# Hybrid attention and recurrence block: the final norm's weights loaded and spread at the start, and the residual's identity product in two halves

**Profile.** One profiled execution on the slowest core, in us unless ns is written; L12 is line 12 of the kernel. 1 busy time (PEld: TensorE's weight loads), 2 busy tenths in 40 slices (PEclk: granted clock), 3 DMA queues, 4 the chain that ended last, 5 costly groups with the idle time before them and its releaser, 6 DMA issues.

```text
span 198.7 us, 2475 instructions; the slowest of 8 cores (196.6 to 198.7 us)
## 1 busy us (share of the span) xinstructions
PE 179.1 (90%) x962; PEld 96.3 (48%) x962; DVE 79.1 (40%) x156; ACT 74.2 (37%) x129; POOL 27.1 (14%) x64
## 2 busy tenths in 40 slices
PE   8599999999999899997999889990999999998681
PEld 8478778997376343234643323320223335762220
DVE  1187767798322999679971311001001010110102
ACT  2276922317998997998120101300101000400001
POOL 6022002244901233011110000100000000000000
PEclk9969999999999999999999999997579999999999
DMA  6999999999999999999999999999999999999911
GB/s 128 162 373 309 333 338 333 340 336 346 338 328 341 346 350 326 350 343 341 331 340 323 305 345 346 348 336 341 343 348 340 345 346 335 350 341 338 282 51 53
DMA packets 9376, 62.34 MB, mean 314 GB/s; under 512 B 1170, under 2 KB 1298, under 8 KB 2324
## 3 DMA queue, kind: packets, MB, share of 16 engines
q1 hardware_dynamic: 9364, 62.19, 94.0%
HBM read 61.92 MB, written 0.26 MB: 313 GB/s over the span
## 4 chain that ended last, share of the span: by engine, by line
PE 46%; DMA 37%; ACT 6%; DVE 4%; SPq 3%; issue 1%; POOL 0%; DVEq 0%; ACTq 0%
DMA late<-in_wts 16%; DMA gf_rows<-in_gf 14%; PE ps L1109 10%; DMA raw<-in_wts 7%; PE ps L1252 7%; PE ps L1013 6%; PE ps L1079 5%; PE ps L1273 2%; PE ps L1092 2%; PE ps L1204 2%; PE ps L1093 2%; PE ps L1091 2%; PE ps L1194 2%; SPq L414 1%; SPq L409 1%; PE ps L1121 1%
## 5 line engine op out<-in xcount | busy, mean ns | idle before, releaser
L1013 PE MATMUL ps<-x_hl,w_hi 128*128 128x512 f32 x64 | 20.4, 420 | 2.6 <-ACT w_hi L554 2.6
L1252 PE MATMUL ps<-late,mix 128*64 128x512 f32 (+1 forms) x128 | 18.4, 434 | 0.0
L1013 PEld LDWEIGHTS ps<-x_hl,w_hi 128*128 128x128 f32 x64 | 13.0, 205 | 5.5 <-issue 2.8
L1079 PE MATMUL ps<-xc,gw 128*128 128x512 f32 x32 | 15.1, 605 | 0.0
L1252 PEld LDWEIGHTS ps<-late,mix 128*64 128x64 f32 x128 | 8.4, 140 | 10.1 <-issue 9.9
L597 ACT ACTIVATE lru<-lru,dec 128x512 f32<-128x512 f32 x16 | 12.2, 818 | 0.0
L707 ACT ACTIVATE s_buf<-ps,st 128x512 f32<-128x512 f32 (+1 forms) x3 | 2.0, 652 | 27.3 <-PE ps L1252 27.2
L1013 PE MATMUL ps<-x_hl,w_lo 128*128 128x512 f32 x32 | 11.6, 398 | 0.1
L1109 PE MATMUL ps<-raw,xg 128*64 128x128 f32 (+2 forms) x88 | 11.0, 402 | 0.0
L593 ACT ACTIVATE lru<-ps,hb 128x512 f32<-128x512 f32 x16 | 10.4, 693 | 0.6 <-PE ps L1079 0.4
L977 DVE COPY mix<-ps 128x512 f32<-128x512 f32 (+1 forms) x2 | 1.3, 626 | 23.3 <-PE ps L1223 23.3
(11 more groups left out here) (212 smaller groups left out, 308.3 us busy)
## 6 DMA issues: line engine op xcount, KB each, us to landing
late<-in_wts SPq DMA_DIRECT2D x21, 1024.0 KB, 22.0
raw<-in_wts SPq DMA_DIRECT2D x19, 1024.0 KB, 20.7
lru<-in_wts SPq DMA_DIRECT2D x6, 1024.0 KB, 26.3
gw<-in_wts SPq DMA_DIRECT2D x2, 1024.0 KB, 26.0
xc<-in_wts SPq DMA_DIRECT2D x2, 1024.0 KB, 27.7
xs<-in_wts SPq DMA_DIRECT2D x2, 1024.0 KB, 27.6
small<-in_w_small SPq DMA_DIRECT2D x1, 1280.0 KB, 22.9
raw<-in_xT SPq DMA_DIRECT2D x2, 512.0 KB, 7.0
```

The lines of the kernel that those rows point to most:

```text
L1013: return mm(ps[:, n, :], unit(u, 2)[w][:, i, P * n:P * n + P], x_hl[:, k, x, :], start=start, stop=stop)
L1079: mm(ps[:, gate_bank(pair, part), :], gw[:, d, part, n, :], xc[:, n, :], start=True, stop=True).then_inc(gate_done, 1)
L1252: ins = mm(ps[OWN * side:OWN * side + OWN, bank, at:at + width], h2T[:, j // 2, j % 2, :], raw_slot(l)[:, col:col + width], start=not j, s ...
```

**Starting point.**

- three timed runs: 203.57, 210.76, 210.89 us
- profiled execution, slowest core (core 2): span 198.7 us
- PE / DVE / ACT / POOL busy: 90% / 40% / 37% / 14% of the span
- DMA: 62.34 MB, mean 314 GB/s
- chain that ended last: PE 46%, DMA 37% (of the span: load into `late` 16%, `gf_rows` 14%), ACT 6%, DVE 4%
- 16 warming products at the start: 0.98 to 7.51 us
- span and granted clock, cores 0 to 7: 196.6 to 198.7 us, 0.956 to 0.966

**Computes.**

```python
h = rmsnorm(x, norm1_g)                       # x: 1 x 512 x 1024, float32
proj = h @ w_in                               # q_a, kv_a, k_rope, lru_x, lru_y, gate logits
attn = mla_mixer(...) @ w_o_attn              # 8 heads, latent keys and values
rec = (gelu(lru_y) * rglru_bidir(...)) @ w_o_lru
merged = g_attn * attn + g_rec * rec          # sigmoid gates
x = x + merged @ w_out
h2 = rmsnorm(x, norm2_g)
x = x + (silu(h2 @ w_ffn_gate) * (h2 @ w_ffn_up)) @ w_ffn_down    # D_FF = 2816
return rmsnorm(x, final_g)
```

**Patch.** The transfer of the final norm's weights goes from SyncE, behind the 1st load of `FD0`, to ScalarE's queue as its first instruction. It lands in the tile `gate`, which is free at the start. TensorE does 11 warming products in place of 16 and then the product that spreads the weights, into PSUM bank 6; ScalarE copies the result into a tile of its own, ahead of `rstd_bc`, and TensorE waits for that copy before it writes bank 6 again. In the FFN the spreading product, its copy and two waits are gone, and the identity product of 128 rows by 128 columns is two products of 64 by 64, one for each half of the partitions.

```diff
--- before.py
+++ after.py
@@ -38,7 +38,7 @@
 C_LY, C_G = C_LX + W, C_LX + 2 * W
 
 
-WARM = 16
+WARM = 11
 
 DIAGONALS = ((0, 128, 0), (128, 128, 0), (128 + 64, 64, 0), (128, 64, -64), (256, 64, -64), (256 + 64, 64, -64))
 PRM = {}
@@ -198,7 +198,7 @@
         prm = sb("prm", [P, N_PRM])
         cst = sb("cst", [P, N_CST])
         eye = sb("eye", [P, 3 * P])
-        gf_rows = sb("gf_rows", [2, P + 512])
+        gf = sb("gf", [P, 512])
         ones = sb("ones", [P, P])
         st = sb("st", [P, 64])
         spw = sb("spw", [P, 6, 8])
@@ -210,7 +210,8 @@
         yt = gate[:, 1, 0:NB * OWN].rearrange("p (n w) -> p n w", n=NB)
         q_tok = gate[:, 0, :]
         q_tm, q_sq = gate[:, 0, 0:P], gate[:, 0, P:2 * P]
-        fin, f_gf, scratch, gf = (small[:, 512 * i:512 * i + 512] for i in range(4))
+        fin, f_gf, scratch = (small[:, 512 * i:512 * i + 512] for i in range(3))
+        gf_rows = gate[0:2, :, :].rearrange("p a n -> p (a n)")[:, 0:P + 512]
         ps = ctx.enter_context(nc.psum_tensor("ps", [P, 8, 512], F32))
 
         def par(name, i, n=1):
@@ -349,7 +350,7 @@
         B_OLAT, B_O = 1, 2
         B_X = 6
         B_OA, B_OL, B_MT, B_WO, B_X2T, B_SS2 = 0, 1, (5, 3), 4, (7, 6), 2
-        B_FG, B_FU, B_AT, B_DN, B_SSF, B_GF = (0, 3), (1, 6), (5, 7), 4, 2, 7
+        B_FG, B_FU, B_AT, B_DN, B_SSF, B_GF = (0, 3), (1, 6), (5, 7), 4, 2, 6
 
         def gate_bank(pair, part):
             return 2 * (pair % 2) + part
@@ -429,9 +430,6 @@
             sync.dma_start(small[:, 512:3072], w_small).then_inc(small_in, 16)
             for l in range(6, N_LOADS):
                 load(l)
-                if l == NATIVE_OF["FD0"][0]:
-
-                    sync.dma_start(gf_rows[:, :], gf_d).then_inc(gf_in, 16)
             sync.wait_ge(out_ready, 1)
             sync.dma_start(out[:, :], fin).then_inc(stored, 16)
             sync.wait_ge(stored, 16)
@@ -544,6 +542,7 @@
                 nc.scalar.activation(x_hl[:, k, 0, :], raw_slot(X_LOADS[k // 4])[:, SEQ * (k % 4):SEQ * (k % 4) + SEQ], ACT.Copy,
                                      scale=par("g1", k)).then_inc(x_high, 1)
 
+            act.dma_start(gf_rows, gf_d).then_inc(gf_in, 16)
             act.wait_ge(const_ready, 1)
             nc.scalar.activation(stat(FIRST), ones[:, 0:1], ACT.Copy)
             act.wait_ge(prm_in, 16)
@@ -568,6 +567,8 @@
                                      raw_slot(X_LOADS[i // 2])[:, 1024 * (i % 2):1024 * (i % 2) + 1024],
                                      ACT.Square).then_inc(sq_ready, 1)
             hi_next(1)
+            act.wait_ge(gf_done, 1)
+            nc.scalar.activation(gf[:, :], ps[:, B_GF, :], ACT.Copy).then_inc(gf_ready, 1)
             act.wait_ge(bc_done, 1)
             nc.scalar.activation(rstd_bc[:, :], ps[:, B_BC, :], ACT.Copy).then_inc(bc_ready, 1)
             hi_next(1)
@@ -697,9 +698,6 @@
 
             act.wait_ge(rd2_ready, 1)
             for c in range(LAST + 1):
-                if c == 1:
-                    act.wait_ge(gf_done, 1)
-                    nc.scalar.activation(gf, ps[:, B_GF, :], ACT.Copy).then_inc(gf_ready, 1)
                 width = CHUNKS[c]
                 native_done(act, f"FG{c}", -1)
                 if c >= 2:
@@ -983,7 +981,7 @@
 
             dve.wait_ge(gf_ready, 1)
             dve.wait_ge(ssf_ready, 1)
-            nc.vector.tensor_tensor(f_gf, ps[:, B_DN, :], gf, ALU.mult).then_inc(f_gf_ready, 1)
+            nc.vector.tensor_tensor(f_gf, ps[:, B_DN, :], gf[:, :], ALU.mult).then_inc(f_gf_ready, 1)
             dve.wait_ge(root_f, 1)
             nc.vector.reciprocal(stat(RF), stat(ROOT_F)).then_inc(rf_ready, 1)
             dve.wait_ge(f_gf_ready, 1)
@@ -1020,6 +1018,8 @@
             pe.wait_ge(const_ready, 1)
             for _ in range(WARM):
                 mm(ps[:, B_SS, 0:P], ones[:, :], ones[:, :], start=True, stop=True)
+            pe.wait_ge(gf_in, 16)
+            mm(ps[:, B_GF, :], gf_rows[:, 0:P], gf_rows[:, P:P + 512], start=True, stop=True).then_inc(gf_done, 1)
             for i in range(2):
                 pe.wait_ge(x_high, i + 1)
                 pe.wait_ge((first_half, w_half)[i], 1)
@@ -1057,6 +1057,7 @@
                     ins.then_inc(ss_done, 1)
                 if n == 2:
 
+                    pe.wait_ge(gf_ready, 1)
                     pe.wait_ge(eye_step, len(DIAGONALS) + 1)
                     pe.wait_ge(diag_ready, NT)
                     for t in range(NT):
@@ -1255,8 +1256,6 @@
 
             def features_turned(c):
                 pe.wait_ge(a_ready, c + 1)
-                if c == 1:
-                    pe.wait_ge(gf_ready, 1)
                 turned(a_tm[c % 2], B_AT[c % 2], 0, CHUNKS[c] // P).then_inc(aT_done, 1)
 
             def ffn_out(c, first=0, last=4):
@@ -1280,9 +1279,9 @@
             mm(ps[:, B_SS2, 0:1], dup, stat(SS2), start=True, stop=True).then_inc(ss2_done, 1)
             ffn_in(0, 0, 2, 4)
             ffn_in(0, 1)
-            pe.wait_ge(gf_in, 16)
-            mm(ps[:, B_DN, :], ident, x2, start=True, stop=False)
-            mm(ps[:, B_GF, :], gf_rows[:, 0:P], gf_rows[:, P:P + 512], start=True, stop=True).then_inc(gf_done, 1)
+            for side in range(2):
+                rows = slice(OWN * side, OWN * side + OWN)
+                mm(ps[rows, B_DN, :], ident[rows, rows], x2[rows, :], start=True, stop=False)
             for c in range(1, LAST + 1):
                 if c >= 2:
                     pe.wait_ge(a_ready, c - 1)
```

**Estimate beforehand.** The prediction took the weight stream to bound the kernel: 8 to 11 us of TensorE removed would become waits for loads, so 203.57 + 0.0, perhaps minus 0.3 us, gave 203.5 us, range 202.3 to 210.9 us.

**Effect.** The edit cost 2.9% of the run time.

| | median us | range us | runs |
|---|---|---|---|
| before | 210.89 | 203.57 to 212.62 | 5 |
| after | 209.37 | 209.11 to 209.64 | 5 |

The ratio on record is 1.0286, interval 1.0256 to 1.0316. That ratio can't be read without one fact: it sets three executions of the changed kernel, in which cores of both dies ran at a lower granted clock, against a single one of the kernel before, 203.57 us, that the four others lie over 7 us above. The clocks of that single execution are not on record. The medians stand the other way, 209.37 / 210.89 = 0.993.

The account below looks back on a forecast made before the run.

Parts of the forecast that it names:

- The weight stream sets the end: Whole kernel: DMA engines full from 10 us, 62.34 MB unchanged; last load lands at 190.22 us, then 3.68 us of matmuls.
- 203.57 us plus nothing: Whole kernel: the time before, 203.57 us, plus 0.0, perhaps minus 0.3 us, since nothing removed shortens the weight stream.
- The gap of 4.54 us and the half clock go, and it changes nothing: FFN: TensorE's 4.54 us wait for the final norm's weights and 0.50 clock at 140 to 145 us go; later loads absorb it.
- forecast 8 to 11 us of TensorE: FFN: TensorE time removed: 4.54 us wait, 2.07 us spreading product, part of 2.08 us identity product, some half-clock matmul time.
- At the front no later wait gets longer: Front: the spread replaces five warming products where TensorE had 2.63 us to spare before 10.14 us, lengthening no later wait.
- At most all but a quarter of the identity product's time if the halves overlap: FFN identity product, 2.08 us: at most all but a quarter saved if two 64-row halves overlap and the clock is up.
- The clock falls again near the end through short waits: Kernel's end: TensorE about six tenths busy for 30 us, clock falls, last 3.68 us of matmuls double: 207.3 us; slower chance 0.06.
- The rival: Strongest way to slower: granted clock falls from partial idling, doubling the last 3.68 us of matmuls to 207.3 us; slower chance 0.06.

**Why the prediction was wrong.**

**Main cause of the measured time.** The 209.37 us are the time of a core whose granted TensorE clock fell to 0.81 at about 74 us and stayed there, not the time of the load stream. In the profiled execution cores of the changed kernel with that clock had spans of 206.4 to 207.7 us, its cores at 0.98 to 0.99 had 197.7 to 201.7 us, and the time goes by the slowest. The change didn't bring the fall. A mean clock under 0.93, the mark of it, stands in 142 of 320 core spans of the kernel before (44%) and in 58 of 136 of the changed kernel (43%); the kernel before has it in 34 of the 40 executions whose clocks are known, at 205.4 to 212.3 us. It comes some 70 us before the changed part of the FFN; and with the other part of the change, the move to the front, made alone, 2 of 12 executions had all clocks up. With zeros for the big weight matrix, the same instructions and number of bytes, the clock never fell in 24 executions, and the kernels took 200.05 us before and 199.35 us after. So the 1.0286 on record isn't what the change costs: it goes by one execution of the kernel before, 203.57 us, whose clocks are not on record and whose like was not met again (the 40 others took up to 199.97 us or at least 205.4 us). At like clocks the change is neutral (199.35 against 200.05 us with zeros) or a gain: the medians of spans at the lower clock are 206.9 against 207.8 us on one chip and 206.7 against 208.4 us on another.

**"The weight stream sets the end": right for one clock only.** The prediction read it from a profile in which all eight cores had clocks of 0.956 to 0.966. At full clock it held: after the change the chain still ends with a load that lands at 189.31 us and 3.68 us of matmuls. At 0.81 the loads are all but done at 193 us, TensorE is busy 122.7 of the 124 us from 76 to 200 us, and the last product ends at 203 us. There TensorE is the limit.

**"203.57 us plus nothing": the step that failed.** The prediction took the one low time of the kernel before as the base, as the time of the load stream, and used 210.8 us, near two of its three times, only to widen the range. It did not ask what a time 7 us higher meant with the profile at hand. A profile of 198.7 us beside timed runs of 203.57, 210.76 and 210.89 us was a sign that the profiled execution isn't the one that most runs are like. What the runs showed in its place is a base of about 210 us with TensorE as the limit: 209.93 and 210.69 us are the medians of the kernel before on two chips. In hindsight, 210.8 us less the 1.26 us that the spreading product takes at that clock gives 209.5 us; 209.37 us were measured. That the stated range of 202.3 to 210.9 us holds 209.37 us is luck: its upper end was put there for the other times of the kernel before, and nothing in the working led to it.

**"The gap of 4.54 us and the half clock go, and it changes nothing": right at full clock.** In the core that kept its clock both went, and its waits for weight loads from 130 us on grew from 3.2 to 10.1 us: the time was handed to the transfers. Of the forecast 8 to 11 us of TensorE the rows show the gap, 4.54 us, the spreading product, 2.07 us, and 1.07 us of the identity product (nearly all of it the half clock), together 7.7 us. With only the weights moved to the front and the identity product left whole, executions in which no clock fell took 199.53 and 199.76 us, against 199.35 to 199.97 us of the kernel before. At the lower clock there was no gap to remove, as TensorE got to that product only at 145 us and found the weights there. There the change did shorten the work: with the weights late and only the halves made, TensorE took 57.56 us from the halves to its last product, and 56.29 us in the changed kernel.

**"At the front no later wait gets longer": no loss to see, but the front matters at the lower clock.** The slowest core of the changed kernel waited 2.3 us there for VectorE's part of the split weights, where the slowest core of before hadn't. Such waits come in cores of both forms of the front, and over all profiled cores TensorE had the front behind it at a median of 36.6 us in place of 36.7 us. At 0.81, where next to nothing makes TensorE wait later, a core that is late here ends late: of the four such cores, the first to leave the front, at 36.4 us, had a span of 206.4 us, and the last, at 37.8 us, had 207.7 us.

**"At most all but a quarter of the identity product's time if the halves overlap": the overlap came, the gain didn't.** The halves did overlap: their four instructions of 0.59 to 0.64 us each fit into 1.07 us. But a half takes as long as the whole, whose two instructions take 0.59 and 0.70 us, so the overlap only wins back what the cut costs. On the chain the halves stand with 1.01 us where the clock is 1.00, and the whole product, with the weights moved to the front, with 1.06 us. Of the 2.08 us that it took before the change, one half was the half clock after the gap, and cutting it in two gave nothing to see: with the halves as the only change the kernel took 210.71 us, before 210.69 us.

**"The clock falls again near the end through short waits": did not happen.** TensorE was busy 3.12 of 5 us at 185 to 190 us in the undisturbed core and its clock read 1.00. The rival named the right quantity, the granted clock, but from idling; the fall that cost the time came at full load.

The Trainium skill, "TensorE: Matmul & The Clock Gate", section "Seeing it yourself", tells of a limit on peak current that holds a die at 13/16 of the clock under dense matmuls on several cores, and says that all-zero operands don't trip it. 13/16 is 0.8125. The traces agree with the figure (0.81), and the runs with zeros for the weights with the other statement (no fall in 192 core spans). They differ in the extent: by the Trainium skill the whole die is slowed, while here executions with just two slow cores of eight are common (9 of 40 of the kernel before, 7 of 17 of the changed one), for one with cores 0 and 1 at 0.866 and 0.863 and cores 2 and 3 at 0.985 and 0.971. That a limit on current is what acts here fits these runs, but none of them measured a current.

What stays open: whether the changed kernel ever runs with all eight clocks up on real data. It did in none of 17 executions, the kernel before in 6 of the 40 whose clocks are known. All 6 were on one chip, among 29, and the changed kernel had 6 executions there: with the same chance, none in 6 would come in (23/29)^6 = 25% of cases. On a second chip neither kernel had one, in 11 and 6 executions. The shares by core, 43% and 44%, give no sign of a difference. Also open is what set the clock, and so the time, of the 203.57 us.

**What to carry to other kernels.**

Before forecasting, set the span of the profile beside the timed runs: where most runs lie well above it, ask at which clock they ran and which engine is the limit there, and forecast for that. This kernel, with TensorE 90% busy beside a full load stream, is bound by the stream at full clock and by TensorE at 0.81, so the same edit is worth nothing to see in one and its full instruction time, about 1.3 us, in the other. Compare spans of cores with like granted clock, and use zeros in the weights as a cheap test of whether a lower clock comes from the data.

**What the runs showed of the hardware that was not expected.**

- The granted clock fell to 0.81 in pairs of cores (0 and 1, 2 and 3, 4 and 5, 6 and 7), between 72 and 76 us in all 14 low cores of four profiled executions, and read 0.81 up to 200 us. No pair was ever split (one core under a mean of 0.93, the other over it) in the 616 core spans with real weights, and other pairs of the same execution could stay at 1.00.
- The fall depended on the data: 44% of core spans of the kernel before with real weights, none of 96 with zeros.
- Two 64 by 64 identity products of 512 columns in float32 took 1.01 us together, one of 128 by 128 took 1.06 us. The halves overlapped, but each of their instructions took 0.59 to 0.64 us, as long as one of the whole (0.59 and 0.70 us), so the cut gained nothing to see.
- A transfer of two rows took 26.98 us from issue to landing behind the weight loads in the kernel before; in another of its executions, the one with zeros, 31.19 us.
